# Feed-forward phases two at a time: a new order of Strassen products and second products in an encoder step

### What is the reference?

```python
h = x + W_out(...)                       # attention, pooling and memory branches, merged
a = jax.nn.relu(_rmsnorm(h, g) @ w_up)   # first product, 1024 -> 4096
x = h + (a * a) @ w_down                 # second product, 4096 -> 1024
y = _rmsnorm(x, g_final)                 # final rows
```

### What was edited?

The order of `items` becomes: two phases, then all eight units of an earlier pair's second product (before: one phase, then four units; three phases stood in a row at the start, now four). The preparing of the weights' parts for the second phase of a pair moves from the units into the first phase. The new sums at the seam are spread over the end of phase 13 and the eight units behind it, and the sum for product 6 is made third, so that GpSimd's last two sums need three parts and not five. `first_down` waits for each bank just ahead of its first matmul. ScalarE moves the rows of the first final tiles to SBUF beside the last four units, and divisions on VectorE (`fin_out`) lag two tiles behind the additions.

```diff
+    SEAM = PAIRED // 2
     for s in range(PAIRED):
         for i in range(S_PARTS):
             items.append(("strassen", s, i))
-        if s >= 2:
-            for n in range(KT // 2):
-                items.append(("down", s // 2 - 1, KT // 2 * (s % 2) + n))
+        if s >= 2 and s % 2:
+            for n in range(KT):
+                items.append(("down", s // 2 - 1, n))
 
     def prepared(x):
         if kind == "down":
-            last = 2 * s + 2 + i // (KT // 2)
-            return [(last + 1, i % (KT // 2))] if last + 1 < PAIRED else []
+            after_pair = 2 * s + 4
+            return [(after_pair, i - KT // 2)] if i >= KT // 2 and after_pair < PAIRED else []
         ready = [(s, CH + i)] if i < S_PARTS - CH else []
-        if s < 2 and i >= S_PARTS - CH:
+        if (s < 2 or s % 2 == 0) and i >= S_PARTS - CH:
             ready.append((s + 1, i - (S_PARTS - CH)))

-    PART_ORDER = (0, 1, 3, 4, 6, 2, 5)
+    PART_ORDER = (0, 1, 6, 3, 4, 2, 5)

-    for n, where in enumerate((("strassen", PAIRED // 2 - 1, 2), ("strassen", PAIRED // 2 - 1, 3),
-                               ("strassen", PAIRED // 2 - 1, 5), ("strassen", PAIRED // 2 - 1, 6),
-                               ("down", CHUNKS // 2 - 2, KT // 2), ("down", CHUNKS // 2 - 2, KT // 2 + 1),
-                               ("down", CHUNKS // 2 - 2, KT // 2 + 2))):
+    for n, where in enumerate((("strassen", SEAM - 1, 2), ("strassen", SEAM - 1, 3), ("down", SEAM // 2 - 2, 0),
+                               ("down", SEAM // 2 - 2, 1), ("down", SEAM // 2 - 2, 2), ("down", SEAM // 2 - 2, 4),
+                               ("down", SEAM // 2 - 2, 5))):

# part_sum, GpSimd
-                reached(pool, "part_lo", S_PARTS * f + (1, 1, 5, 5)[n])
+                reached(pool, "part_lo", S_PARTS * f + (1, 1, 3, 3)[n])

# first_down, TensorE
-                for j in range(3):
-                    emptied(pe, s.b + j - 3)
                 pe.wait_ge(w_lo, s.c + 1)
                 for lo, hi in ((0, CH - 1), (CH - 1, CH)):
                     for j in range(3):
+                        if lo == 0:
+                            emptied(pe, s.b + j - 3)

# ScalarE, end
                 if kind == "down" and s == CHUNKS - 2 and i >= KT // 2:
+                    fin_rows(i - KT // 2)
                     last_hi(i - KT // 2)
-            for u in range(FIRST_LAST):
+            fin_stats(0)
+            fin_stats(1)
+            for u in range(CH, len(STARTS)):
                 fin_rows(u)
-                fin_stats(u)
-            for u in range(FIRST_LAST, len(STARTS)):
-                fin_rows(u)
-                if u > FIRST_LAST:
-                    fin_stats(u - 1)
+                fin_stats(u - 2)
+            fin_stats(len(STARTS) - 2)
             fin_stats(len(STARTS) - 1)

# VectorE, end
-            for u in range(FIRST_LAST):
+            for u in range(3):
                 fin_out(u)
             for u in range(FIRST_LAST, len(STARTS)):
                 for c in range(2):
                     fin_add(u, c)
-                fin_out(u)
+                fin_out(u - 2)
+            fin_out(len(STARTS) - 2)
+            fin_out(len(STARTS) - 1)
```

### Where does the old version spend its time?

One profiled execution on the slowest core, in us unless ns is written; L12 is line 12 of the kernel. 1 busy time (PEld: TensorE's weight loads), 2 busy tenths in 40 slices (PEclk: granted clock), 3 DMA queues, 4 the chain that ended last, 5 costly groups with the idle time before them and its releaser, 6 DMA issues. The chain is left out here.

```text
span 1978.9 us, 32961 instructions
## 1 busy us (share of the span) xinstructions
PE 1916.1 (97%) x12619; PEld 1880.2 (95%) x12619; DVE 1217.4 (62%) x2272; ACT 841.3 (43%) x1663; POOL 499.4 (25%) x536
## 2 busy tenths in 40 slices
PE   7999999999999999999999999999999899999998
PEld 7999999999989999999999999999999899999997
DVE  6675545454557655644334457687777777777765
ACT  6444434353546544432223332344444444444445
POOL 0003324150611123000000002364443543333320
PEclk9999999999999999999999999999999899999999
DMA  6451311213166533443233213233322222332323
GB/s 184 112 137 45 95 46 54 91 34 98 47 224 214 184 112 118 141 150 124 66 102 91 72 35 117 94 99 90 88 86 86 77 78 90 88 91 87 91 85 96
DMA packets 241585, 198.86 MB, mean 100 GB/s; under 512 B 16654, under 2 KB 216334, under 8 KB 241301
## 3 DMA queue, kind: packets, MB, share of 16 engines
q1 hardware_dynamic: 241429, 196.75, 33.0%
HBM read 164.85 MB, written 31.87 MB: 99 GB/s over the span
## 5 line engine op out<-in xcount | busy, mean ns | idle before, releaser
L1546 PE MATMUL ps<-act_hi,w_hi 128*128 128x384 f32 x1128 | 388.1, 344 | 2.7 <-ACT gate L2039 1.4
L1546 PE MATMUL ps<-act_hi,w_lo 128*128 128x384 f32 x1128 | 379.1, 336 | 0.0
L1546 PE MATMUL ps<-act_lo,w_hi 128*128 128x384 f32 x1128 | 378.7, 336 | 0.0
L565 DVE TENSOR_TENSOR w_lo<-w_raw,w_hi 128x512 fp32r<-128x512 f32 (+1 forms) x200 | 177.6, 888 | 150.4 <-ACT w_hi L547 150.2
L1530 PE MATMUL ps<-ffs_hi,w_hi 128*128 128x288 f32 x832 | 248.4, 299 | 13.1 <-DVE w_lo L565 8.9
L1530 PE MATMUL ps<-ffs_hi,w_lo 128*128 128x288 f32 x832 | 247.5, 298 | 0.0
L1530 PE MATMUL ps<-ffs_lo,w_hi 128*128 128x288 f32 x832 | 247.5, 297 | 0.0
L1515 PE MATMUL ps<-bp_hi,pw_hi 128*128 128x288 f32 x784 | 231.9, 296 | 0.2 <-DVE pw_lo L2432 0.2
L1515 PE MATMUL ps<-bp_lo,pw_hi 128*128 128x288 f32 x784 | 231.7, 296 | 0.0
L1515 PE MATMUL ps<-bp_hi,pw_lo 128*128 128x288 f32 x784 | 231.6, 295 | 0.0
L547 ACT ACTIVATE w_hi<-w_raw 128x512 fp32r<-128x512 f32 (+1 forms) x200 | 152.5, 763 | 163.2 <-PE ps L1530 121.7
(11 more groups left out here) (347 smaller groups left out, 4205.4 us busy)
## 6 DMA issues: line engine op xcount, KB each, us to landing
w_raw<-in_w_down_dram SPq DMA_DIRECT2D x112, 256.0 KB, 3.0
pair_raw<-in_w_up_dram SPq DMA_DIRECT2D x28, 1024.0 KB, 5.5
w_raw<-in_w_in_dram SPq DMA_DIRECT2D x44, 512.0 KB, 4.3
merged<-prod SPq DMA_DIRECT2D x48, 192.0 KB, 1.9
prev<-merged SPq DMA_DIRECT2D x48, 192.0 KB, 4.6
foxs_kraw<-in_cache_fox_k_dram SPq DMA_DIRECT2D x8, 1024.0 KB, 5.6
foxs_vraw<-in_cache_fox_v_dram SPq DMA_DIRECT2D x8, 1024.0 KB, 6.1
x_in<-in_x_prompt_dram SPq DMA_DIRECT2D x8, 512.0 KB, 4.5
```

The lines of the kernel that those rows point to most:

```text
L565: nc.vector.tensor_tensor(W[c % 2][1][:, 0:kt, :], w_raw[c % 2][:, 0:kt, :], W[c % 2][0][:, 0:kt, :].bitcast(F32), ALU.subtract).then_inc( ...
L1546: last = nc.tensor.matmul(bank(b)[:, 0:width], W[k][a][:, t, :], moving[z][:, t, j * width:(j + 1) * width], start=(t == 0 and n == 0), st ...
```

### What were the times without the change?

| | us |
|---|---|
| median of three executions | 1977.52 |
| lowest, highest | 1975.61, 1979.29 |
| the profiled execution | 1980.66 |
| its span | 1978.9 |
| TensorE busy | 1916.1 (97%) |
| one Strassen phase, undisturbed (84 matmuls) | 11.18 |
| four units of the second product, undisturbed (96 matmuls) | 12.72 |
| phases 0, 1, 2 and the first unit: span in which the trace has 1.33 of TensorE idle | 1268.67 to 1306.72 |
| the four units at the seam, from the end of phase 13 to the start of phase 14 | 28.71 (1566.71 to 1595.42) |
| from the end of the last product to the end of the span | 1972.8 to 1978.9 |

### What was expected?

The prediction took TensorE to bound the block, so only its waits and the lower clock behind them could move. Gains of 5, 7 and 3 us (15) against losses of 13 and 6 (19) gave 1982 us, range 1965 to 1991.

### Did it help?

New time over old: 1.0095, so slower.

| | before | after |
|---|---|---|
| median, us | 1976.57 (4 executions) | 1995.72 (4 executions) |
| lowest, highest | 1975.54, 1979.29 | 1994.64, 1997.23 |
| profiled execution | 1980.66 | 1994.64 |
| its span | 1978.9 | 1992.9 |

The changed kernel is slower: ratio 1.0095, interval 1.0080 to 1.0109, or 19.15 us by the medians. The two spans differ by 14.0 us only, since the profiled execution of before was 4 us longer than its median; that part lies ahead of the first unit (its matmuls began after 1210.73 us of other work before, 1206.70 after).

The account below looks back on a forecast made before the run.

Parts of the forecast that it names:

- Main cause: Pairs 4-5, 6-7, 8-9: late tile's scaling falls between phases, odd phase's first square 4 us later; 13 us lost for three pairs.
- the four phases at the start: Four phases in a row at the start, same late tile behind phase 2: cost 6 us more than the 1.1 us before.
- the 3 us of that wait: Second unit of pairs 4-5, 6-7, 8-9: TensorE waits some 3 us, 4.3 us with the clock's share.
- slack: Odd phase's first square on GpSimd: about 1 us of its 4 us delay is absorbed before TensorE waits.
- the order of the same matmuls is worth nothing by itself: Whole block: undisturbed phases and units run back to back; only TensorE's waits, and the lower clock behind longer ones, can move.
- the seam, 7 us gained: Seam: 16 us lost before; ScalarE no longer blocks, but squares behind GpSimd's 6.6 us sums delay VectorE's additions; 9 stay lost.
- the first unit, 5 us gained: Ahead of the first unit: waits bank by bank remove nearly all of the 3.4 us wait and some 2 us of clock.
- the final rows, 3 us gained: Final rows: 6 us gained, 3 given back since two more divisions and stores follow the last matmul.

### Why was the prediction wrong?

The forecast was 1982 us within 1965 to 1991, slower as the likeliest; measured were 1995.72. The side and the main mechanism were right, the sum was 14 us short, and the range did not hold the time.

**Main cause, right, and somewhat too small.** The prediction said: in the pairs 4-5, 6-7 and 8-9 GpSimd's scaling of a late tile now falls between the two phases, the first square of the odd phase comes 4 us late, TensorE waits 3 us at the second unit, with the clock 4.3 us each, 13 together, and 6 more in the four phases at the start. The trace has waits of 3.53, 3.24 and 3.23 us there, and 6.3, 4.8 and 5.1 us over back to back, 16.1 together; the start lost 9.3 us against 2.4 before. This is the main cause of the outcome: with those scalings moved behind the odd phases, and nothing else, the kernel took 1979.98 us instead of 1995.72, so 15.7 of the 19 us came back. The gains of the diff hid a part of the loss: the old order with only the new waits at the first unit and the new final rows took 1969.35 us, so the new order with its new sums costs 26.4 us.

**Luck in the 3 us of that wait.** The prediction had the square 4 us late and took 1 us off for slack. The square starts 9.83 us into the odd phase of an undisturbed pair and 13.17, 12.86 and 12.86 us into phases 5, 7 and 9: 3.0 to 3.3 us late. And there is no slack, since the undisturbed pair already waits 0.42 us at the same place. The two errors cancel. The prediction's reading of this square before, 8.9 us into phase 1, took the start of phase 0 from a table that has it at 1268.67 us; the trace has its first matmul at 1267.66, so it is 9.9 us, and the old start lost 2.4 us and not the 1.1 that was counted.

**What it left out: the path.** The prediction let the late square reach TensorE without saying by which job. It was the splitting of the second unit's weights, ready in SBUF but queued on ScalarE and VectorE behind the late quarter. With only that split moved ahead, and the scalings left between the phases, the kernel took 1980.91 us. The two causes lie in series, and either cut brings most of it back (15.7 and 14.8 us); both cuts together were not run.

**Failed: "the order of the same matmuls is worth nothing by itself".** This is the largest term that was missing. For this program's queues it is not so. Each of the seven pairs without a late tile between its phases or a seam waits 0.42 to 0.49 us at the same second unit and takes 48.5 instead of 47.8 us: 5 us that the sum had no term for. With the split of the second unit's weights moved ahead they took 47.8 us, so the price is that of one job's place in the queues.

**Failed: the seam, 7 us gained.** The pair at the seam takes 60.25 us, 12.5 over back to back, where the old order lost 16 us: 3.5 gained, half of the forecast. The prediction had the wait on VectorE's additions; the longer one stood at the second unit's weights (6.92 us), and one of 2.45 us stood at an addition in the third unit. The timeline of VectorE after shows what came before them:

```profile
1571.32 3.47 DVE L2426 TENSOR_TENSOR bp_lo<-quad,bp_hi 128x1152 fp32r<-128x1152 f32 x1
1574.71 0.44 DVE L2449 TENSOR_TENSOR quarter<-usum,ps 128x288 f32<-128x288 f32 x1
...
1575.44 2.14 DVE L2470 TENSOR_TENSOR ffs_lo<-squared,ffs_hi 128x288 fp32r<-128x288 f32 x1
```

The second part's low half ran for 3.47 us and a square's for 2.14 us, both beside GpSimd's two sums (1570.68 to 1577.26), and the quarters were read behind them. With the sums behind the squares, and then with all parts moved too, the waits changed place and name (3.54 us for weights; 4.47 us for h), and the pair took 57.44 and 57.63 us; the kernel's time did not move (1995.51 and 1995.47 us). What the prediction did not weigh is VectorE: it was busy for 53.7, 53.2 and 52.6 us of this pair in the three kernels, and TensorE needs 47.8 us for it back to back. As long as all this work stands in the one pair, it cannot hide behind TensorE. A part of it is operations that ran long beside GpSimd (3.47 us for one that took 1.36 us elsewhere at the seam), so the least that it could take is not known, and what would make the seam cheap was not found.

**Half right: the first unit, 5 us gained.** The waits bank by bank removed the 3.4 us. Tried with the old orders, the stretch from the first unit to phase 0 fell from 56.93 to 51.06 us; in the changed kernel it is 53.76, because a wait of 2.46 us for an addition of VectorE came up behind it. VectorE after, ahead of that addition:

```profile
1215.22 3.48 DVE L2426 TENSOR_TENSOR bp_lo<-quad,bp_hi 128x1152 fp32r<-128x1152 f32 x1
1218.62 3.13 DVE L565 TENSOR_TENSOR w_lo<-w_raw,w_hi 128x512 fp32r<-128x512 f32 x1
```

They ran beside two sums of GpSimd (1214.81 to 1221.21 us). In the old order of the parts, with the same waits bank by bank, the same two kinds took 1.35 and 0.68 us there, GpSimd's next sum began only after them, and there is no such wait. So the wait is put down to the new order of the parts, which brings GpSimd's sums forward; that one change was not undone alone.

**Right: the final rows, 3 us gained.** The prediction had the waits there gone, worth 6 us, and 3 us given back behind the last product. It was 3.2 us net by the trace. In the old order with the new final rows it was 2.5 us. Three divisions follow the last addition, two more than before; they are seen on VectorE after:

```profile
1983.92 0.69 DVE L2485 TENSOR_TENSOR fin_h<-ps,fin_h 128x512 f32<-128x512 f32 x1 [2.10 <-PE ps L1478]
1984.53 0.15 DVE L2493 RECIPROCAL small<-small 128x1 f32<-128x1 f32 x1
1984.71 1.41 DVE L2498 SCALAR_TENSOR_TENSOR fin_y<-fin_h,small,gfin 128x512 f32<-128x512 f32 x2
...
1986.24 1.42 DVE L2498 SCALAR_TENSOR_TENSOR fin_y<-fin_h,small,gfin 128x512 f32<-128x512 f32 x2
...
1987.76 1.41 DVE L2498 SCALAR_TENSOR_TENSOR fin_y<-fin_h,small,gfin 128x512 f32<-128x512 f32 x2
```

The span ends 9.0 us behind the last product instead of 6.1, and so gives back half of what TensorE won. The terms by which the sum fell short: seam 3.5, the pairs' own price 5.0, disturbed pairs 3.1, first unit 1.8, start 0.8, together 14 (18 by the trace against the 4 of the forecast).

### What carries over to other kernels?

When an order is regrouped, list what every other engine does in the gaps that disappear: here a job of some 4 us, of an engine busy for 25% of the time, sat in the gap behind each of eight phases, and grouping moved half of these jobs between two phases and cost 15.7 us. Place such a job where the group is followed by slack. And split or convert operands that are ready ahead of any job that may wait: in an in-order queue, work that waits for nothing is as late as what stands before it, and moving one such job recovered 14.8 us, nearly as much as moving the late job itself.

### What did the runs show of the hardware?

Operations of VectorE with two SBUF inputs ran longer here while GpSimd worked: the low part of a square took 1.52 us at 1364.94, beside a weight sum of GpSimd, and 0.45 us at 1368.99. At the seam, one low part of 1152 columns took 3.47 us and another, with the same shape, 1.36 us. An addition with one input in PSUM (1574.71) kept its 0.44 us beside the same sums of GpSimd. The Trainium skill, "SBUF — State Buffer", section "SBUF: two separate sides", says that the two engines share a pair of ports as an exclusive lock held for a whole instruction; these rows agree with it: GpSimd's sum ran from 1364.87 to 1366.15, and VectorE's operation, begun at 1364.94, ended 0.3 us behind it, where it takes 0.45 us undisturbed.

The granted clock fell behind longer waits, but a wait's length alone did not set the price. In the changed kernel, blocks whose longest wait was 3.2 to 4.4 us had a mean clock of 0.94 to 0.97 and lost 1.6 to 3.7 us beyond their waits; in these kernels, blocks whose longest wait was 2.13, 1.25, 1.12, 0.72 or 0.42 us had 1.00. But with the late tiles and the seam's sums both moved, the pair at the seam had a wait of 3.55 us and a clock of 1.00, while with the seam's sums moved alone a wait of 3.54 us at the same place was followed by 0.59 on the mean of 7 us. Where the weights were split earlier, one wait of 3.53 us became two of 1.25 and 0.38 us, and the pair took 4.1 us less, more than the whole wait.
